# Decay attention: scores from high and low parts in place of one F32 product

**Profiler page.** How to read it: one execution, slowest core, us unless ns; L and a number is a source line. 1 busy time by engine, 2 the same in 40 slices (tenths; PEclk the granted TensorE clock), 3 DMA queues, 4 the chain that set the end, 5 groups by cost and what they waited for, 6 DMA issues and landing times.

```text
span 2504.2 us, 31059 instructions
## 1 busy us (share of the span) xinstructions
PE 2480.1 (99%) x11653; PEld 2019.6 (81%) x11653; DVE 1415.0 (57%) x2409; ACT 1293.5 (52%) x1989; POOL 1499.3 (60%) x1018
## 2 busy tenths in 40 slices
PE   8999999999999999999999999999999999999998
PEld 6888887888888788888888888878877778888887
DVE  7999863154455524444441899985598642633202
ACT  6889744276577632222232888954246562423222
POOL 5999665443453555444465799956445556645653
PEclk9999999999999999999999999999999999999999
DMA  7888722355556323223222778852422242222221
GB/s 212 193 177 188 168 102 86 105 144 151 142 141 155 108 99 102 90 95 101 98 90 99 171 183 179 192 141 84 137 91 86 85 143 101 85 101 101 90 95 68
DMA packets 72480, 311.82 MB, mean 125 GB/s; under 512 B 8107, under 2 KB 8331, under 8 KB 58892
## 3 DMA queue, kind: packets, MB, share of 16 engines
q1 hardware_dynamic: 49164, 224.07, 26.8%
q0 software_dynamic: 23168, 85.78, 17.8%
HBM read 303.92 MB, written 5.89 MB: 124 GB/s over the span
## 4 chain that ended last, share of the span: by engine, by line
PE 90%; DVE 8%; ACT 1%; DMA 1%; issue 1%; DVEq 0%; ACTq 0%
PE ps L64 87%; DVE ps L81 6%; PE ps L67 2%; DVE AR L81 0%; DVE ST L97 0%; DVE AR L73 0%; DMA WL<-in_weights 0%; ACT AR L70 0%; DVE AR L77 0%; DMA AR<-in_x 0%; ACT WH L70 0%; ACT L70 0%; DVE DG L73 0%; DVE SQ L73 0%; ACT WL L70 0%
## 5 line engine op out<-in xcount | busy, mean ns | idle before, releaser
L64 PE MATMUL ps<-HH,WH 128*128 128x512 f32 x3072 | 1212.4, 395 | 0.5 <-ACT WH L70 0.2
L64 PE MATMUL ps<-HL,WH 128*128 128x512 f32 x3072 | 1188.1, 389 | 0.0
L64 PE MATMUL ps<-HH,WL 128*128 128x512 f32 x3072 | 1094.3, 390 | 3.5 <-DMA WL<-in_weights 3.4
L73 POOL TENSOR_TENSOR WL<-WR,WH 128x1024 fp32r<-128x1024 f32 x273 | 677.9, 2504 | 674.8 <-ACT WH L70 659.5
L64 PEld LDWEIGHTS ps<-HH,WH 128*128 128x128 f32 x3072 | 577.1, 188 | 127.5 <-issue 4.5
L64 PEld LDWEIGHTS ps<-HH,WL 128*128 128x128 f32 x3072 | 577.2, 188 | 124.8 <-DMA WL<-in_weights 4.0
L64 PEld LDWEIGHTS ps<-HL,WH 128*128 128x128 f32 x3072 | 577.4, 188 | 116.5 <-issue 1.7
L70 ACT ACTIVATE WH<-WR 128x1024 fp32r<-128x1024 f32 (+1 forms) x404 | 409.2, 1046 | 441.0 <-PE ps L64 441.0
L81 DVE SCALAR_TENSOR_TENSOR ps<-AR,VEC,ps 128x512 f32<-128x512 f32 x652 | 449.6, 760 | 7.0 <-ACT ps L70 1.6
L73 POOL TENSOR_TENSOR AR<-AR 128x512 f32<-128x512 f32 x210 | 313.5, 1708 | 18.1 <-DVE HL L81 8.6
L70 ACT ACTIVATE AR<-ps 128x512 f32<-128x512 f32 (+3 forms) x263 | 135.3, 524 | 226.8 <-PE ps L64 140.0
(11 more groups left out here) (190 smaller groups left out, 2050.1 us busy)
## 6 DMA issues: line engine op xcount, KB each, us to landing
WR<-in_weights SPq DMA_DIRECT2D x105, 1024.0 KB, 4.8
WR<-in_weights SPq DMA_DIRECT2D x194, 512.0 KB, 4.8
WL<-in_weights POOLq DMA_DIRECT2D x131, 512.0 KB, 7.4
AR<-negc_rows POOLq DMA_DIRECT2D x16, 640.0 KB, 4.5
gate_rows<-WR SPq DMA_DIRECT2D x14, 256.0 KB, 3.3
AR<-gate_rows SPq DMA_DIRECT2D x14, 256.0 KB, 5.3
AR<-in_x SPq DMA_DIRECT2D x2, 1024.0 KB, 6.2
AR<-bias_by_distance POOLq DMA_DIRECT2D x1, 2048.0 KB, 8.6
```

The costliest lines, as they stand in the source:

```text
L64: return Op(None if self.e is None else self.e.matmul(o, l, r, start=first, stop=last, skip_group_check=True))
L73: return Op(None if self.e is None else self.e.tensor_tensor(o, a, b, op))
```

**Starting point.**

| | us |
|---|---|
| median of 3 runs | 2506.01 (2505.83 to 2506.2) |
| the profiled execution's own time | 2506.3 |
| span of the profiled execution | 2504.2 |
| TensorE busy | 2480.1 (99%) |
| weight loads busy (beside the products) | 2019.6 (81%) |
| VectorE busy | 1415.0 (57%) |
| ScalarE busy | 1293.5 (52%) |
| GpSimd busy | 1499.3 (60%) |

**Task.**

```python
def forgetting_attention_mixer(h, w_in, f_bias, q_norm_g, k_norm_g, w_out):
    ...
    q = rms_norm(q.reshape(b, s_len, FOX_HEADS, FOX_HEAD_DIM), q_norm_g)
    k = rms_norm(k.reshape(b, s_len, FOX_HEADS, FOX_HEAD_DIM), k_norm_g)
    ...
    o = blocked_forgetting_attention(q, k, v, c).reshape(b, s_len, D_INNER)
    return (o * jax.nn.silu(z)) @ w_out

def blocked_forgetting_attention(q, k, v, c):   # for each block of 128 queries:
    ...
        logits = jnp.einsum("bqhd,bkhd->bhqk", q_blk, k,
                            preferred_element_type=jnp.float32) * scale
        logits = logits + c_blk[..., :, None] - c[..., None, :]
        ...
        p = jax.nn.softmax(logits, axis=-1)
        return jnp.einsum("bhqk,bkhd->bqhd", p.astype(v.dtype), v)
```

**Modification.** ScalarE copies the normalised queries and keys, rounded, into QKH (on the place that the second BPT buffer had). VectorE subtracts these from QN and KN and writes the rounded rest, QKL, over them. Each of the four score products becomes three F32R products that add up in one PSUM bank: high with high, high queries with low keys, low queries with high keys. The two copies stand in ScalarE's program behind the copies of the first two turned blocks, in steps 1 to 16 of the loop; the two subtractions stand in VectorE's program between the two copies of raw queries and keys. The turned shares have one buffer, so their copies wait for the weighing of the head before in place of two heads before.

```diff
--- before.py
+++ after.py
@@ -181,6 +181,7 @@
         HT = sb("HT", 2 * T)
         SQ = sb("SQ", 2 * T)
         DG = sb("DG", 2 * T)
+        AR_AT = nc.sbuf_base
         AR = sb("AR", 20960)
         banks = [ctx.enter_context(nc.psum_tensor(f"ps{i}", [P, T], F32)) for i in range(8)]
 
@@ -192,6 +193,10 @@
 
         def ar(o, n=T):
             return AR[:, o:o + n]
+
+        def at_ar(name, o, n=T):
+
+            return nc.alloc_sbuf_tensor_at(name, [P, n], F32R, offset=AR_AT + 4 * o)[:, :]
 
         def hs(tile, k, sl=slice(0, T)):
             return tile[:, k * T + sl.start:k * T + sl.stop]
@@ -1391,11 +1396,14 @@
         b_t, b_ev, b_w, b_o, b_mask = (sig(n) for n in ("b_t", "b_ev", "b_w", "b_o", "b_mask"))
         BZ = [ar(i * T) for i in range(KE)]
         BV = [ar(16 * T + i * NB * T, NB * T) for i in range(2)]
-        BPT = [ar(24 * T + i * 1280, 1280) for i in range(2)]
+        BPT = ar(24 * T, 1280)
+
+        QKH = [at_ar(f"QH{i}", 24 * T + 1280 + i * T) for i in range(2)]
         BP = [ar(29 * T + OFF[i], (i + 1) * P) for i in range(NB)]
         B1 = 29 * T + 1280
         RAW = [ar(B1 + i * T) for i in range(2)]
         QN, KN = ar(B1 + 2 * T), ar(B1 + 3 * T)
+        QKL = [at_ar(f"QL{i}", B1 + (2 + i) * T) for i in range(2)]
         CB, C_OFF = ar(B1 + 4 * T, 1280), [1152, 896, 512, 0]
         WHOLE = (0, 15)
         NEGC = ar(B1 + 7 * T)
@@ -1479,7 +1487,7 @@
             op.then_inc(b_t, h, i)
 
         def weigh_tensor(pe, h, i):
-            s, g, o = h % 2, h // 4, (h % 4) * P
+            g, o = h // 4, (h % 4) * P
             if i == 0:
                 if h % 4 == 2 and h < 12 or h == 0:
                     pe.wait_ge(b_vev_v, (h + 2) // 4, 3)
@@ -1492,12 +1500,12 @@
             pe.wait_ge(*turned(h, i))
             for k in range(i + 1):
                 op = pe.mm(banks[3][:, i * P:(i + 1) * P], BV[g % 2][:, k * T + o:k * T + o + P],
-                           BPT[s][:, OFF[i] + k * P:OFF[i] + (k + 1) * P], i == 0 and k == 0, k == i)
+                           BPT[:, OFF[i] + k * P:OFF[i] + (k + 1) * P], i == 0 and k == 0, k == i)
             op.then_inc(b_w, h, i)
 
         def scores_tensor(pe, h):
-            pe.wait_ge(b_nrm, h, 0, 4)
-            pe.wait_ge(b_nrm, h, 1, 4)
+            pe.wait_ge(b_nrm, h, 0, 5)
+            pe.wait_ge(b_nrm, h, 1, 5)
             for i in range(NB):
                 if i == 0:
                     pe.wait_ge(*((b_ttr, h - 1, 3) if h else (b_ft,)))
@@ -1509,7 +1517,10 @@
                     pe.wait_ge(*((b_var, h, 0) if h < 15 else (b_ttr, h, 0)))
                 else:
                     pe.wait_ge(b_ttr, h, 0 if h < 15 else 1)
-                pe.mm(logit_bank(h, i), QN[:, i * P:(i + 1) * P], KN[:, 0:(i + 1) * P], True, True).then_inc(b_s, h, i)
+                q, k, o = slice(i * P, (i + 1) * P), slice(0, (i + 1) * P), logit_bank(h, i)
+                pe.mm(o, QKH[0][:, q], QKH[1][:, k], True, False)
+                pe.mm(o, QKH[0][:, q], QKL[1][:, k], False, False)
+                pe.mm(o, QKL[0][:, q], QKH[1][:, k], False, True).then_inc(b_s, h, i)
 
         def logit_bank(h, i):
             return banks[((4, 5, 3, 6) if h == 0 else (4, 5, 2, 4) if h < 15 else (4, 5, 4, 5))[i]][:, 0:(i + 1) * P]
@@ -1649,15 +1660,20 @@
                 dve.wait_ge(b_nrm, h, half, 3)
                 dve.stt(o, o, 1.5, RAW[half], ALU.add, ALU.mult).then_inc(b_nrm, h, half, 4)
 
+        def normal_low_vector(dve, h):
+            for half, o in enumerate((QN, KN)):
+                dve.wait_ge(b_y, h, "high", half)
+                dve.tt(QKL[half], o, QKH[half], ALU.subtract).then_inc(b_nrm, h, half, 5)
+
         def turned(h, i):
 
             return (b_sh, h, i, "turned") if h == 14 and i < 2 else (b_ev, h, i)
 
         def copy_turned_vector(dve, h, i):
             dve.wait_ge(b_t, h, i)
-            dve.wait_ge(b_w, h - 2, 3)
+            dve.wait_ge(b_w, h - 1, 3)
             n = (i + 1) * P
-            dve.copy(BPT[h % 2][:, OFF[i]:OFF[i] + n], banks[6 + i % 2][:, 0:n]).then_inc(b_sh, h, i, "turned")
+            dve.copy(BPT[:, OFF[i]:OFF[i] + n], banks[6 + i % 2][:, 0:n]).then_inc(b_sh, h, i, "turned")
 
         def shares_vector(dve, h, some):
             r = small(4, "b_r", h)
@@ -1710,6 +1726,8 @@
                     normal_vector(dve, h - 1)
                 if h < 16:
                     keep_vector(dve, h, 0)
+                if 1 <= h <= 16:
+                    normal_low_vector(dve, h - 1)
                 if h < 16:
                     keep_vector(dve, h, 1)
                 if 1 <= h <= 16:
@@ -1750,10 +1768,10 @@
 
         def copy_turned_scalar(act, h, i):
             act.wait_ge(b_t, h, i)
-            if h >= 2:
-                act.wait_ge(b_w, h - 2, 3)
+            if h:
+                act.wait_ge(b_w, h - 1, 3)
             n = (i + 1) * P
-            act.act(BPT[h % 2][:, OFF[i]:OFF[i] + n], banks[6 + i % 2][:, 0:n], ACT.Copy).then_inc(b_ev, h, i)
+            act.act(BPT[:, OFF[i]:OFF[i] + n], banks[6 + i % 2][:, 0:n], ACT.Copy).then_inc(b_ev, h, i)
 
         def layer_b_scalar(act):
             split_hi(act, FIRST_B + 1)
@@ -1789,6 +1807,10 @@
                 if h >= 2 and h != 16:
                     copy_turned_scalar(act, h - 2, 0)
                     copy_turned_scalar(act, h - 2, 1)
+                if 1 <= h <= 16:
+                    for half, o in enumerate((QN, KN)):
+                        act.wait_ge(b_nrm, h - 1, half, 4)
+                        act.act(QKH[half], o, ACT.Copy).then_inc(b_y, h - 1, "high", half)
                 if h < 16:
                     act.wait_ge(b_p, h, 1)
                     if h:
```

**Outcome.** Change in run time: +0.5%.

| | before | after |
|---|---|---|
| median, us | 2506.11 (2505.83 to 2506.96) | 2518.36 (2517.95 to 2520.28) |
| span of the profiled execution | 2504.2 | 2516.8 |
| TensorE busy | 2480.1 | 2480.5 |
| VectorE busy | 1415.0 | 1461.5 |
| ScalarE busy | 1293.5 | 1310.5 |

The ratio is 1.005, 95% interval 1.0032 to 1.0067: the change costs 12.3 us. TensorE is busy just as long as before, so the time is nearly all waiting. All of the net loss lies in the attention: the same product of the projection stands 1.58 us later in the trace after at 501 us and 14.28 us later at 863 us. (The 1.6 us at the start come and go with the granted clock outside the attention: 0.89 against 0.94 before in the stretch from 10 to 40 us, 1.00 against 0.96 from 1310 to 1390 us; they are given back by 1395 us.)

The account below looks back on a forecast made before the run. TensorE, busy 99% of the span, was taken to set the end. The sum was 2506.0 before, plus 4.8 us at the last head and 0.5 for dearer score products: 2511.3 us, range 2505.5 to 2514.0.

Parts of the forecast that it names:

- The last head: Last step: rounding copies ahead of head 14's turned shares on ScalarE delay the scores, +5 us less 0.3.
- in the other heads the copies and subtractions fit before the scores: Attention heads except the last: ScalarE's copies and VectorE's subtractions finish before TensorE needs them; no time was added.
- the less likely branch: Attention scores: narrow rounded blocks cost no extra, 1.88 us a head against 2.15 in F32, -4 us over fifteen heads.
- dear price: Attention scores: 128-column rounded block costs 0.21 us a pass, 2.18 a head, +0.5 us over fifteen heads; chance 0.6.
- the cheap branch: Attention scores: three rounded passes per block take 1.88 us a head against 2.15; -4 us over fifteen heads.

**Why the prediction was wrong.**

**The main cause.** The change made the kernel 12.3 us slower (2506.1 to 2518.4) because its feeding operations came to stand where TensorE waits for them, in two ways: in three of the sixteen steps VectorE's two subtractions met GpSimd's weight splits, waited for them and took 5.3 us in place of 1.3, and in the last step ScalarE's two rounding copies stood ahead of copies that TensorE needed at once. With the splits of those three steps held behind the subtractions the kernel took 2512.5 us; with the last step's split held too and the last two rounding copies moved back, the same arithmetic took 2505.98 us, against 2506.18 for the kernel before.

**Slower, but out of the range.** A time of 2511.3 us was forecast, with 2505.5 to 2514.0 as the range; the measured time lies 4.4 us above it.

**The last head: right in mechanism, about 1 us too small.** The forecast said that head 14's turned shares would wait behind the rounding copies, and put 4.8 us for it into the sum. TensorE idled 5.24 us there, and the distance to the last head grew by 5.97 us, some of it because the granted clock stood at 0.50 (the 1.2 GHz level) just behind that idle time (854.1 to 857.4 us).

**The step that failed: "in the other heads the copies and subtractions fit before the scores".** The forecast put the subtractions at nothing in these heads and did not look at what GpSimd does beside them. A subtraction that began while a GpSimd subtraction of 128x1024 was running took 2.50 and 2.83 us, one that waited for GpSimd's work on the squares 1.53 to 1.93, and one that found GpSimd idle or was ahead of it 0.67 to 0.69. Steps 3, 7 and 11 lost 2.15 us each in this way, 6.5 in all. GpSimd's split was set to start right after the normalisation, at the very semaphore count behind which the change put the two subtractions; with the split held until they were done, alone, the time fell to 2512.5 us.

**The loss is a wait, and the trace before already showed it.** Wherever a subtraction was slowed, it ended about 0.55 us after the GpSimd instruction that was running: it lost what was left of that instruction, not a fixed factor. It goes the other way too: where the subtractions were ahead, GpSimd's operation on the squares took 2.02 us in place of 1.04. Which operations wait can be read from the kernel before. There 42 VectorE operations of two 128x512 inputs, both in AR (in SBUF), began inside a GpSimd TENSOR_TENSOR; all of them ended 0.55 us after it and took 1.33 to 2.89 us, where 92 such operations beside an idle GpSimd took 0.68 to 0.69. With one input in PSUM and the other in SBUF, 87 began inside one as well and took 0.67 to 0.73 us. One pair of each kind, VectorE above and GpSimd below, in the kernel before:

```profile
1202.38 2.77 DVE L73 TENSOR_TENSOR AR<-AR 128x512 f32<-128x512 f32 x1
1201.76 2.85 POOL L73 TENSOR_TENSOR WL<-WR,WH 128x1024 fp32r<-128x1024 f32 x1
...
1733.42 0.69 DVE L73 TENSOR_TENSOR X<-X,ps 128x512 f32<-128x512 f32 x1 [0.67 <-PE ps L64]
1731.90 2.41 POOL L73 TENSOR_TENSOR WL<-WR,WH 128x1024 fp32r<-128x1024 f32 x1 [5.84 <-ACT WH L70]
```

The Trainium skill says the same of the chip (GPSIMD Engine Reference, section 1, Specifications): GpSimd's SBUF interfaces are shared with VectorE, and contention arises, among others, with VectorE instructions that have two SBUF inputs. By that rule the splits had to cost here, and the trace agrees: 5.26 us against 1.28 for the pair. GpSimd lost far less there, 5.14 us for two halves against 4.7 in the kernel before.

**A second loss came with the first.** In step 7 TensorE idled 2.35 us, and from 656.0 to 659.0 us, soon after it had started again, the granted clock was 0.54 and 0.50 (the 1.2 GHz level), so that score passes of 512 columns came 0.43 us apart in place of 0.23. The distance to the next head grew by 1.35 us, while at the two other such places, after 1.98 and 2.35 us of idling at a clock that stayed 1.00, it shrank by 0.2 to 0.3. With the splits of the three steps held back TensorE did not idle there, the clock stayed at 1.00, and the same distance grew by 0.13 us.

**The price of the products: the less likely branch held.** The forecast gave 0.6 to a dear price for rounded products of 128 columns. They follow at 0.11 us, and a head gains 0.27 us (17.35 to 17.08), which is what the cheap branch said (2.15 less 1.88). This error went the other way and made the miss smaller. Where the subtractions are slowed by GpSimd's squares the scores wait for them and the gain is only 0.08 us. So the nine distances without one of the losses gave back 1.6 us together, not the 4 us of that branch for fifteen heads, and the distance from the first head to the second took 0.8 us more.

**The sum.** 6.5 us at three splits, 6.0 at the last head, 1.35 after the half clock, 0.8 at the first heads, less 1.6 elsewhere and 0.3 in the last score blocks: 12.7 us, of the 12.6 by which the span grew.

**What was tested and fell.** Moving the last head's rounding copies behind the turned shares alone gave 2520.3 us, not the 4 to 5 us less that had been expected: the wait for ScalarE went, but GpSimd's split, which had been held up by the same order, now began with the subtractions (5.62 us for the pair), and TensorE waited 5.9 us for those. The late wait had hidden another. With the splits of the other three steps held back as well, the kernel took 2512.8 us, no less than with those splits held back alone. The single buffer of turned shares, alone in the kernel before, took 2506.8 against 2506.3 us (ratio 0.9993 to 1.0011), so it has no part in the loss that can be measured.

**Left open.** Why the clock fell after 2.35 us of idling in step 7 and not after the same 2.35 us in step 11 was not tried. The 0.8 us at the first heads were not followed up; they are still there when all the other waits are gone.

**What to carry to other kernels.**

When a VectorE operation with two SBUF inputs is added, look at what GpSimd does at that moment, not only at VectorE's free time: in step 3 of the kernel before VectorE was free for 1.68 us between the two copies, and that was not enough for 1.3 us of work. The wait is as long as what is left of GpSimd's instruction, so narrower GpSimd instructions should cost less; that was not tried. A semaphore that starts another engine "when the normalisation is done" has to move when the end of that work moves. And an operation put ahead of others in an engine's fixed order is judged at the step where the pipeline drains, where nothing covers its wait; taking one wait away there can let two others meet.

**What the runs showed of the hardware that was not expected.**

A VectorE subtraction of 128x512 took 0.67 to 0.69 us alone and 2.49 to 2.88 us when it began during a GpSimd subtraction of 128x1024, ending about 0.55 us after it each time; the GpSimd pair grew by a tenth only (4.7 to 5.14 us). The order decides who pays: beside an operation of 128x512 on the squares that began later, the subtraction kept its 0.67 us and GpSimd's 1.04 us became 2.02. A rounded (F32R) product with 128 columns came at the distance of its weight load, 0.11 us, with no dearer rate for narrow blocks: three of them cost 0.33 us, where the same block in F32 is two passes that came 0.11 us apart in the trace before, 0.22 in all. The narrowest block thus loses a little, and the gain of a head comes from the wider ones.
